# Attention outputs computed transposed, with probabilities scaled before they are turned

## The chip, the cores and the metric

The kernel runs on one NeuronCore of a Trainium2 chip, in float32 throughout. The metric is the device time of one execution in microseconds (us), as a median over runs. The engines named below are TensorE (PE; its weight loads are PEld), VectorE (DVE), ScalarE (ACT), GpSimd (POOL) and SyncE (SP, which issues the DMAs). Each engine works through a queue of its own in program order, and the queues meet only at semaphores.

## The reference

Two layers are computed for 256 tokens of width 1024. The first is a hybrid layer: a gated delta rule branch with 4 heads of 128, and a sparse attention branch with 8 heads of 64 in two groups of 4 that share keys and values. The second is a Hyena and Fourier mixer followed by a mixture of 32 experts. The change concerns the sparse attention branch of the first layer. Per block of 128 queries it computes

```python
p_cmp = jnp.where(vis, jax.nn.softmax(jnp.where(vis, sc, NEG_INF), axis=-1), 0.0)
o_cmp = jnp.einsum('bgrqn,bgnd->bqgrd', p_cmp.astype(vc.dtype), vc)
...
o_sel = sum(jnp.einsum('bgrqk,bgqkd->bqgrd', p_sel[..., s * SEL_BLOCK:(s + 1) * SEL_BLOCK],
                       vs_flat[flat[..., s]]) for s in range(n_top))
...
o_win = jnp.einsum('bgrqk,bkgd->bqgrd', p_w.astype(vw.dtype), vw)
return gb[..., 0:1] * o_cmp + gb[..., 1:2] * o_sel + gb[..., 2:3] * o_win
...
merged = (jax.nn.sigmoid(merge_a) * jnp.einsum('bse,ed->bsd', o_a, w_branch_gdn)
          + jax.nn.sigmoid(merge_b) * jnp.einsum('bse,ed->bsd', o_b, w_branch_nsa))
```

With 256 tokens every visible block is selected, and the window of 512 covers all tokens, so selected and window attention are both plain causal attention over the tokens so far, with keys and values of their own.

## The kernel before

The program is written out by hand for each engine, with no scheduler: a loop in each engine's function issues that engine's share, and waits on named semaphores. In the stretch that matters two pieces of work are interleaved. The delta rule inverts a triangular matrix in six levels (lines 935 to 955) and then runs four chunks of 64 tokens (lines 971 to 995), where the state of a chunk depends on the one before. Between its steps every engine calls `attention_step(t)` with the same t, from 0 to 25. What a step contains differs by engine, and may be nothing. Steps 0 to 11 lie between the levels, 12 to 19 at the chunks, and 20 to 25 after them, around the projection of the delta rule's output (`project_branch(0, ...)`, line 1004).

Steps 0 to 7 make the compressed attention. There are at most 16 compressed blocks, so the probabilities of one query block for 8 heads are one tile of 128x128 (`p_cmp`). DVE masks them (line 1966), PE turns them (step 6), ACT copies the turned tile out (`p_cmpT`), and PE multiplies it with `v_cmp` (line 884), a block-diagonal tile of 8 heads by 64 columns, so that tokens stand on the partitions. DVE scales the result by gate and softmax sum as it copies it into `o_nsa` (line 1973).

Steps 8 to 25 make selected and window attention as eight jobs, `JOBS`: block b, kind, and half of the heads (4 heads). Jobs 0 to 3 have b = 0 and 128 keys, jobs 4 to 7 have b = 1 and 256 keys. The steps of job q are:

- PE `job_scores(q)` (line 910): four matmuls into two banks, in the step before the previous job's turn.
- DVE `job_maxima(q)` (lines 1993 to 1998): mask, row maximum, and its negative.
- ACT `job_exp(q)` (line 1515): four exponentials, with row sums into `soft`.
- PE `job_turn(q)` (line 921): 4 or 8 transposes of 128x128 into banks 6 and 7, at step 10 + 2q. It waits for the exponentials and for `o_job_out` of job q - 1, since bank 7 is shared.
- ACT copies the turned tile out (line 1505) and then starts `job_exp(q + 1)`.
- PE `job_output(q)` (line 930), at step 11 + 2q: for each head and block of keys one matmul with the turned probabilities as the weights (128x128) and 64 columns of values streaming, into bank 7. `job_scores(q + 2)` follows it.
- DVE `job_out(q)` (lines 2007 to 2014), also at step 11 + 2q: reciprocal of the sums, times gate, then the bank times this factor into `o_part` and `o_part` added into `o_nsa`; `job_maxima(q + 2)` follows.

In a chunk DVE's own work is the new state (line 2056) and the new values (line 2062), which PE's next chunk needs; both stand in DVE's queue around the attention steps.

After the last job PE turns `o_nsa` (8 transposes of 128x128, lines 1021 and 1022), ACT copies the result into `obT`, and PE projects it with `project_branch(1, obT, ...)`. The loads of the weights that come later wait in SP's queue for PE to finish with the ring slots they go into.

An fp32 matmul stands in the trace as two MATMUL records, so a group "x8" is four matmuls of the program.

## Time and profile before

| what | us |
|---|---|
| median of 3 runs (1109.92 to 1111.61) | 1110.99 |
| the profiled execution's own time | 1107.76 |
| its span, first to last instruction | 1105.8 |
| PE busy | 958.3 (87%) |
| DVE busy | 489.1 (44%) |
| ACT busy | 235.3 (21%) |

The page of the profile gives busy time for each engine, 40 slices of the span, and the chain of work that ended last: followed back from the last instruction, at each step to what released it. The stretch of the change lies between 163 and 272 us from the span's start. In the timelines, "[0.53 <-PE ps L953]" is idle time of the engine just before the row and what ended it.

### The profile page before, as it was taken

To read this page: it belongs to the slowest core of one execution; us is meant where nothing else is said; L and a number is where in the kernel's file an instruction comes from. 1 tells how busy PE (TensorE), PEld (TensorE's weight loads), DVE (VectorE), ACT (ScalarE), POOL (GpSimd) and SP (SyncE) were. 2 spreads that over 40 slices of the span, in tenths; PEclk is the share of its full clock that TensorE was granted. 3 is DMA by queue.
4 is the path that set the end of the run, shared out by engine and by line. 5 is a ranking of instruction groups with operands and counts; after the bars stand their busy time and mean duration, and the time that the engine had idled before them with its cause. 6 is when DMAs were issued, how large, how long until landed. Compare 5 with 4: busy or idle time off the path is not lost.

```text
span 1105.8 us, 19262 instructions
## 1 busy us (share of the span) xinstructions
PE 958.3 (87%) x8112; PEld 647.0 (59%) x8112; DVE 489.1 (44%) x1232; ACT 235.3 (21%) x475; POOL 4.7 (0%) x11
## 2 busy tenths in 40 slices
PE   7999999999999999999998988867766677776666
PEld 6986558764489999544685555434433344443433
DVE  4892926653385565557238464312222222221222
ACT  2016113351121111002111032312122221122122
POOL 0100000000000000000000000000000000000000
PEclk9999999989999999999999989978888888888888
DMA  9744432013344444745006468999999999999996
GB/s 367 277 153 153 152 122 110 1 57 132 134 152 153 153 167 191 291 152 197 32 1 276 161 257 374 426 430 428 428 428 428 428 429 429 427 428 428 429 429 264
DMA packets 25965, 289.58 MB, mean 262 GB/s; under 512 B 2968, under 2 KB 4601, under 8 KB 7993
## 3 DMA queue, kind: packets, MB, share of 16 engines
q1 hardware_dynamic: 25912, 288.83, 64.1%
q8 instruction: 40, 0.66, 0.2%
q14 instruction: 13, 0.10, 0.0%
HBM read 287.77 MB, written 1.05 MB: 261 GB/s over the span
## 4 chain that ended last, share of the span: by engine, by line
PE 58%; DMA 30%; DVE 6%; issue 3%; ACT 1%; SPq 1%; ACTq 0%; DVEq 0%
DMA sb_ring<-w_exp 30%; PE ps L1107 11%; PE ps L406 7%; PE ps L743 6%; PE ps L1145 6%; PE ps L705 4%; PE ps L1199 3%; PE ps L1039 3%; PE ps L1008 2%; PE ps L1093 1%; PE ps L732 1%; PE ps L1209 1%; PE ps L1183 1%; PE ps L930 1%; DMA sb_ring<-w_in 1%
## 5 line engine op out<-in xcount | busy, mean ns | idle before, releaser
L406 PE MATMUL ps<-sb_ring,sb_own 128*32 128x256 f32 x1984 | 160.9, 495 | 112.7 <-DMA sb_ring<-w_exp 112.1
L406 PEld LDWEIGHTS ps<-sb_ring,sb_own 128*32 128x32 f32 x1984 | 89.9, 141 | 183.1 <-issue 166.9
L2469 DVE TENSOR_TENSOR sb_own<-sb_own,ps 128x128 f32<-128x128 f32 x32 | 9.2, 288 | 321.0 <-ACT sb_own L1656 321.0
L1107 PE MATMUL ps<-sb_nsa,sb_ring 128*128 128x128 f32 x640 | 74.7, 275 | 0.0
L1107 PEld LDWEIGHTS ps<-sb_nsa,sb_ring 128*128 128x128 f32 x640 | 73.1, 192 | 0.0
L426 PE MATMUL ps<-sb_ring,sb_own 128*32 128x256 f32 (+1 forms) x1024 | 61.8, 383 | 6.3 <-DVE sb_own L2469 5.3
L705 PE MATMUL ps<-sb_ring,sb_hT 128*128 128x512 f32 (+1 forms) x160 | 63.6, 555 | 0.0
L1667 ACT ACTIVATE sb_own<-ps 128x256 f32<-128x256 f32 x32 | 12.3, 385 | 219.8 <-PE ps L406 219.8
L1107 PE MATMUL ps<-sb_hT,sb_ring 128*128 128x128 f32 x480 | 56.9, 275 | 0.0
L1107 PEld LDWEIGHTS ps<-sb_hT,sb_ring 128*128 128x128 f32 x480 | 55.3, 192 | 0.1
L426 PEld LDWEIGHTS ps<-sb_ring,sb_own 128*32 128x32 f32 x1024 | 30.9, 111 | 33.2 <-issue 12.4
L705 PEld LDWEIGHTS ps<-sb_ring,sb_hT 128*128 128x128 f32 x160 | 30.2, 190 | 30.8 <-issue 29.2
L1199 PE MATMUL ps<-sb_hT,sb_ring 128*128 128x256 f32 x192 | 42.1, 379 | 0.0
L1145 PE MATMUL ps<-sb_ring,sb_raw 128*128 128x512 f32 x86 | 42.0, 592 | 0.0
L1663 ACT ACT_TABLE_LOAD x31 | 39.8, 1283 | 0.5
L1199 PEld LDWEIGHTS ps<-sb_hT,sb_ring 128*128 128x128 f32 x192 | 36.4, 190 | 5.8 <-issue 1.0
L441 PE MATMUL ps<-sb_own 32*128 32x256 f32 (+1 forms) x528 | 36.7, 393 | 0.6 <-ACT sb_own L1674 0.6
L389 PE MATMUL ps<-sb_merge,sb_own 128*32 128x256 f32 x512 | 34.2, 379 | 0.5 <-DVE sb_own L454 0.5
L1674 ACT ACTIVATE sb_own<-ps 128x256 f32<-128x256 f32 x31 | 11.9, 384 | 103.1 <-PE ps L426 99.9
L1591 ACT ACTIVATE sb_raw<-ps 128x256 f32<-128x256 f32 x30 | 11.5, 384 | 87.5 <-PE ps L1107 87.5
L1039 PE MATMUL ps<-sb_ring,sb_hT 128*128 128x512 f32 x64 | 28.4, 597 | 0.2 <-ACT sb_hT L1558 0.2
L1145 PEld LDWEIGHTS ps<-sb_ring,sb_raw 128*128 128x128 f32 x86 | 16.3, 190 | 20.6 <-issue 20.6
(532 smaller groups left out, 1453.8 us busy)
## 6 DMA issues: line engine op xcount, KB each, us to landing
sb_ring<-w_exp SPq DMA_DIRECT2D x91, 2048.0 KB, 22.1
sb_ring<-w_in SPq DMA_DIRECT2D x13, 2048.0 KB, 7.9
sb_ring<-w_gu SPq DMA_DIRECT2D x11, 2048.0 KB, 7.9
sb_ring<-w_dn SPq DMA_DIRECT2D x10, 1024.0 KB, 6.6
sb_ring<-w_out SPq DMA_DIRECT2D x4, 2048.0 KB, 8.0
sb_ring<-w_branch SPq DMA_DIRECT2D x2, 2048.0 KB, 8.0
sb_ring<-w_in SPq DMA_DIRECT2D x2, 1024.0 KB, 8.2
sb_ring<-cmp_w SPq DMA_DIRECT2D x1, 2048.0 KB, 8.0
```

The lines of the kernel that those rows point to most:

```text
L389: m = pe.matmul(ps[group(j), 0, 0:256], pick[par][:, b, :], xn[:, b, j * 256:(j + 1) * 256], start=(b == 0), stop=(b == NB - 1))
L406: m = pe.matmul(ps[group(j), 2, 0:256], hgT[:, k, :], w[j // 2][k][:, (j % 2) * 256:(j % 2 + 1) * 256], start=(k == 0), stop=(k == KT - 1))
L426: m = pe.matmul(out[group(q), pieces, :], actT[:, f, :], w[:, pieces, f, q, :], start=(f == 0), stop=(f == 3))
L441: m = pe.matmul(acc[:, q, b, at], pickT[par][group(q), b, :], down_part[group(q), at], start=False, stop=stop, skip_group_check=True)
L705: m = pe.matmul(ps[:, (n + 2) % 4, 0:width], hT[:, k, b * P:(b + 1) * P], w[:, k, 0:width], start=(k == 0), stop=(k == KT - 1))
L743: m = pe.matmul(out[:, i * P:(i + 1) * P] if c < 3 else out, lhs, right[:, k, :], start=start and i == 0 and k == 0, stop=(k == KT // 2 - ...
L1008: m = pe.matmul(ps[:, 4 * br + 2 * b + half, :], src[:, k, b * P:(b + 1) * P], w[:, k, half * BANK:(half + 1) * BANK], start=(k == 0), sto ...
L1039: m = pe.matmul(ps[:, 4 + 2 * b + half, :], hT[:, k, b * P:(b + 1) * P], w[:, k, :], start=(k == 0), stop=(k == KT - 1))
L1107: m = pe.matmul(out[:, i, :], w[:, k, i * P:(i + 1) * P], h[:, k, :], start=start and i == 0 and k == 0, stop=(k == KT // 2 - 1), skip_gro ...
L1145: m = pe.matmul(ps[:, SUM_BANK[j], :], *terms[j], start=(n == 0), stop=(n == N_FC - 1), skip_group_check=True)
L1199: m = pe.matmul(ps[:, hyena_bank(n), i * T:(i + 1) * T], w[:, k, (ct % 4) * P:(ct % 4 + 1) * P], hT[:, k, :], start=(k == 0), stop=(k == K ...
L1663: act.activation(stat[:, 15:16], cols[:, C_EPS:C_EPS + 1], ACT.Silu)
```

## The change

The outputs of all three attentions are now computed with the features on the partitions and the tokens in the columns, in the layout that `project_branch` reads.

- Values become the weights of the matmul and turned probabilities the streaming operand. In `job_output` the two groups' values (64 columns each) stand in two column groups of the array, and write partitions 0 to 63 and 64 to 127 of bank 7; each matmul streams two heads, 256 columns. The matmuls per job go from 4(b + 1) of 64 columns to 2(b + 1) of 256.
- For the compressed part, `v_cmp` is ordered by (r, g, d), made by two DVE instructions, and line 884's two matmuls of 512 columns become eight of 128.
- A factor per token can no longer be applied after the product, where tokens are in the columns. So DVE multiplies the probabilities by gate over sum before PE turns them: once for `p_cmp`, and in a new function `job_scale(q)` for each job. PE's turn waits for `probs_scaled` instead of `probs_ready`. `job_scale(q + 1)` stands ahead of `job_out(q)` in DVE's queue.
- `job_out` is one addition from the bank into `o_nsaT`.
- The final transposes, ACT's two copies into `obT` and their semaphores are gone. The rows of `w_branch_nsa` are reordered on the host.

```diff
-                        m = pe.matmul(ps[:, 4 + b, :], p_cmpT[:, b, :], v_cmp.rearrange("p h d -> p (h d)"), start=True, stop=True)
+                        for r in range(NSA_R):
+                            m = pe.matmul(ps[:, 4 + b, r * P:(r + 1) * P], v_cmp[:, r].rearrange("p g d -> p (g d)"), p_cmpT[:, b, :], start=True, stop=True)
...
-                pe.wait_ge(sig("probs_ready"), q + 1)
+                pe.wait_ge(sig("probs_scaled"), q + 1)
...
-                for h in range(4):
-                    for kb in range(b + 1):
-                        m = pe.matmul(ps[:, 7, h * NSA_D:(h + 1) * NSA_D], probsT[:, h * (b + 1) + kb, :],
-                                      nsa[:, kb, 14 + 4 * kind + h // 2, :], start=(kb == 0), stop=(kb == b))
+                by_head = probsT[:, 0:4 * (b + 1), :].rearrange("p (h k) t -> p h k t", h=4)
+                for kb in range(b + 1):
+                    for g in range(NSA_G):
+                        m = pe.matmul(ps[g * NSA_D:(g + 1) * NSA_D, 7, 0:2 * P], nsa[:, kb, 14 + 4 * kind + g, :],
+                                      by_head[:, 2 * g:2 * g + 2, kb, :], start=(kb == 0), stop=(kb == b))
...
+            project_branch(0, oaT, 1, 1)
             pe.wait_ge(sig("o_nsa_ready"), 1)
             for b in range(NB):
-                transposes(4 + b, [o_nsa[:, b, n * P:(n + 1) * P] for n in range(4)], "ob_turned")
-            project_branch(0, oaT, 1, 1)
-            pe.wait_ge(sig("ob_ready"), NB)
-            for b in range(NB):
                 for half in range(2):
-                    project_branch(1, obT, b, half)
+                    project_branch(1, o_nsaT, b, half)
...
-            for b in range(NB):
-                act.wait_ge(sig("ob_turned"), b + 1)
-                act.activation(obT[:, :, b * P:(b + 1) * P], ps[:, 4 + b, :].rearrange("p (h t) -> p h t", t=P), ACT.Copy)\
-                   .then_inc(sig("ob_ready"), 1)
...
-                    dve.tensor_tensor(v_cmp, spread(ps[:, 4, 128:192], 1, NSA_H), spread(cols[:, C_BLK:C_BLK + NSA_H], 2, NSA_D), ALU.mult)\
-                       .then_inc(sig("kv_cmp_ready"), 1)
+                    for g in range(NSA_G):
+                        ins = dve.tensor_tensor(v_cmp[:, :, g, :], spread(ps[:, 4, 128:192], 1, NSA_R),
+                                                spread(cols[:, C_BLK + g * NSA_R:C_BLK + (g + 1) * NSA_R], 2, NSA_D), ALU.mult)
+                    ins.then_inc(sig("kv_cmp_ready"), 1)
...
-                    dve.tensor_tensor(p_cmp, p_cmp, spread(vis[:, 0], 2, NSA_H), ALU.mult).then_inc(sig("p_cmp_ready"), 1)
+                    dve.tensor_tensor(p_cmp, p_cmp, spread(vis[:, 0], 2, NSA_H), ALU.mult)
...
+                    dve.tensor_tensor(p_cmp, p_cmp, spread(total, 3, CMP_STRIDE), ALU.mult).then_inc(sig("p_cmp_ready"), 1)
...
                     job_maxima(t - 8)
+                    if t == 9:
+                        job_scale(0)
                 elif t > FIRST_TURN and (t - FIRST_TURN) % 2:
                     q = (t - FIRST_TURN) // 2
+                    if q + 1 < N_JOB:
+                        job_scale(q + 1)
                     job_out(q)
...
-            def job_out(q):
+            def job_scale(q):
...
+                p = probs[q % 2][:, 0:4 * nk].rearrange("p (h n) -> p h n", n=nk)
                 dve.wait_ge(sig("probs_ready"), q + 1)
                 link(dve.reciprocal(sums, sums))
                 link(dve.tensor_tensor(by_group, by_group, gate, ALU.mult))
+                dve.tensor_tensor(p, p, spread(sums, 2, nk), ALU.mult).then_inc(sig("probs_scaled"), 1)
+
+            def job_out(q):
...
                 dve.wait_ge(sig("o_job_made"), q + 1)
-                dve.tensor_tensor(o_part, ps[:, 7, 0:256].rearrange("p (g r d) -> p g r d", g=NSA_G, d=NSA_D), spread(by_group, 3, NSA_D), ALU.mult)\
-                   .then_inc(sig("o_job_out"), 1)
+                into = o_nsaT[:, 2 * half:2 * half + 2, b * P:(b + 1) * P]
+                ins = dve.tensor_tensor(into, into, ps[:, 7, 0:2 * P].rearrange("p (r t) -> p r t", t=P), ALU.add)
+                ins.then_inc(sig("o_job_out"), 1)
                 dve.wait_ge(sig("o_job_out"), q + 1)
-                into = job_heads(o_nsa[:, b, :], half)
-                ins = dve.tensor_tensor(into, into, o_part, ALU.add)
```

Three places in the queues show what moves. The lines of the change are those of its own file. First DVE's queue at steps 9 to 11, before: `job_maxima(1)` in the first three rows, the last level of the inverse in the fourth, then `job_out(0)` and the mask of `job_maxima(2)`.

```order
L1994 TENSOR_TENSOR sb_ring<-ps,sb_squares 128x512 [waits scores_made]
L1997 TENSOR_REDUCE sb_soft<-sb_ring 128x4 [waits scores_out]
L1998 TENSOR_SCALAR sb_soft<-sb_soft 128x4 [waits dve_chain]
L2037 TENSOR_TENSOR sb_own<-sb_own,ps 128x256 [waits inverse_ready,step_made] x2
L2007 RECIPROCAL sb_soft<-sb_soft 128x4 [waits probs_ready]
L2008 TENSOR_TENSOR sb_soft<-sb_soft,sb_ctl 128x4 [waits dve_chain]
L2010 TENSOR_TENSOR sb_ring<-ps,sb_soft 128x256 [waits o_job_made,dve_chain]
L2014 TENSOR_TENSOR sb_hT<-sb_hT,sb_ring 128x2x128 [waits o_job_out]
L1994 TENSOR_TENSOR sb_ring<-ps,sb_squares 128x512 [waits scores_made,dve_chain]
```

The same place of the change:

```order
L1991 TENSOR_TENSOR sb_ring<-ps,sb_squares 128x512 [waits scores_made]
L1994 TENSOR_REDUCE sb_soft<-sb_ring 128x4 [waits scores_out]
L1995 TENSOR_SCALAR sb_soft<-sb_soft 128x4 [waits dve_chain]
L2006 RECIPROCAL sb_soft<-sb_soft 128x4 [waits probs_ready]
L2007 TENSOR_TENSOR sb_soft<-sb_soft,sb_ctl 128x4 [waits dve_chain]
L2008 TENSOR_TENSOR sb_ring<-sb_ring,sb_soft 128x512 [waits dve_chain]
L2038 TENSOR_TENSOR sb_own<-sb_own,ps 128x256 [waits inverse_ready,step_made] x2
L2006 RECIPROCAL sb_soft<-sb_soft 128x4 [waits probs_ready]
L2007 TENSOR_TENSOR sb_soft<-sb_soft,sb_ctl 128x4 [waits dve_chain]
L2008 TENSOR_TENSOR sb_ring<-sb_ring,sb_soft 128x512 [waits dve_chain]
L2015 TENSOR_TENSOR sb_hT<-sb_hT,ps 128x2x128 [waits o_job_made]
L1991 TENSOR_TENSOR sb_ring<-ps,sb_squares 128x512 [waits scores_made,o_job_out]
```

`job_scale(0)` now stands between `job_maxima(1)` and the last level, `job_scale(1)` ahead of `job_out(0)`, and one of `job_out`'s two wide instructions is gone.

Second DVE's queue from the third chunk's new values (L2062) to the mask of job 5, before:

```order
L2062 TENSOR_TENSOR sb_own<-sb_own,ps 64x512 [waits uw_ready,ws_made,state_ready]
L2007 RECIPROCAL sb_soft<-sb_soft 128x4 [waits probs_ready]
L2008 TENSOR_TENSOR sb_soft<-sb_soft,sb_ctl 128x4 [waits dve_chain]
L2010 TENSOR_TENSOR sb_ring<-ps,sb_soft 128x256 [waits o_job_made,dve_chain]
L2014 TENSOR_TENSOR sb_hT<-sb_hT,sb_ring 128x2x128 [waits o_job_out]
L1993 COPY sb_ring<-ps 128x4x128 [waits scores_made,dve_chain]
```

And in the change, where L2008 is the first scale of a job with 256 keys:

```order
L2063 TENSOR_TENSOR sb_own<-sb_own,ps 64x512 [waits uw_ready,ws_made,state_ready]
L2006 RECIPROCAL sb_soft<-sb_soft 128x4 [waits probs_ready]
L2007 TENSOR_TENSOR sb_soft<-sb_soft,sb_ctl 128x4 [waits dve_chain]
L2008 TENSOR_TENSOR sb_ring<-sb_ring,sb_soft 128x1024 [waits dve_chain]
L2015 TENSOR_TENSOR sb_hT<-sb_hT,ps 128x2x128 [waits o_job_made]
L1990 COPY sb_ring<-ps 128x4x128 [waits scores_made,o_job_out]
```

What follows the new values is now job 4's scaling, 1024 wide, and only then job 3's output leaves the bank.

Third PE's queue from the last level's product (L942) to `job_scores(2)`, before:

```order
L942 MATMUL ps<-sb_own 64x64 x7
L921 MATMUL ps<-sb_squares,sb_ring 128x128 [waits probs_ready]
L921 MATMUL ps<-sb_squares,sb_ring 128x128 x3
L953 MATMUL ps<-sb_own 64x64 [waits mid_ready]
L953 MATMUL ps<-sb_own 64x64 x7
L953 MATMUL ps<-sb_own 64x64 [waits mid_ready]
L953 MATMUL ps<-sb_own 64x64 x7
L930 MATMUL ps<-sb_nsa,sb_hT 128x64 [waits probsT_ready]
L930 MATMUL ps<-sb_nsa,sb_hT 128x64 x3
L910 MATMUL ps<-sb_ring 128x128 [waits scores_out]
```

And in the change:

```order
L941 MATMUL ps<-sb_own 64x64 x7
L919 MATMUL ps<-sb_squares,sb_ring 128x128 [waits probs_scaled]
L919 MATMUL ps<-sb_squares,sb_ring 128x128 x3
L952 MATMUL ps<-sb_own 64x64 [waits mid_ready]
L952 MATMUL ps<-sb_own 64x64 x7
L952 MATMUL ps<-sb_own 64x64 [waits mid_ready]
L952 MATMUL ps<-sb_own 64x64 x7
L929 MATMUL ps<-sb_hT,sb_nsa 64x256 [waits probsT_ready]
L929 MATMUL ps<-sb_hT,sb_nsa 64x256
L908 MATMUL ps<-sb_ring 128x128 [waits scores_out]
```

PE's order is the same; the turn waits for the scaling instead of the exponentials, and the output is two matmuls instead of four.

## Rows read from the trace of the kernel before

**Rows 1.** The page: chain of work that ended last, shares by engine.

```profile
PE 58%; DMA 30%; DVE 6%; issue 3%; ACT 1%; SPq 1%; ACTq 0%; DVEq 0%
```

**Rows 2.** Waits of SP's queue: line, waited for, us in total, times, longest.

```profile
SPq L596 <- PE ps L1199: 72.4, 1, 72.4
```

**Rows 3.** PE's timeline, levels 3 to 5: start, us, instruction, idle before it.

```profile
180.53 0.44 PE L687 MATMUL ps<-sb_squares,sb_ring 128*128 128x128 f32 x2
...
182.96 1.98 PE L884 MATMUL ps<-sb_ring 128*128 128x512 f32 x4
...
190.11 1.34 PE L942 MATMUL ps<-sb_own 64*64 64x64 f32 x32 [0.43 <-DVE sb_own L2037]
191.38 0.66 PE L921 MATMUL ps<-sb_squares,sb_ring 128*128 128x128 f32 x4
...
193.05 1.10 PE L930 MATMUL ps<-sb_nsa,sb_hT 128*128 128x64 f32 x8
```

**Rows 4.** DVE's timeline, steps 5 and 9.

```profile
180.05 0.42 DVE L1966 TENSOR_TENSOR sb_ring<-sb_ring,sb_vis 128x256 f32<-128x256 f32 x1
180.40 0.24 DVE L1967 RECIPROCAL sb_soft<-sb_soft 128x16 f32<-128x16 f32 x1
180.67 0.25 DVE L1969 TENSOR_TENSOR sb_soft<-sb_soft,sb_ctl 128x8 f32<-128x8 f32 x2
...
191.98 0.17 DVE L1998 TENSOR_SCALAR sb_soft<-sb_soft 128x4 f32<-128x4 f32 x1
```

**Rows 5.** The chain in order of time: start, us, what.

```profile
240.92 6.96 PE ps L1008 x16
247.88 1.73 PE ps L930 x16
...
253.10 0.87 PE ps L687 x8
...
324.64 125.06 PE ps L1107 x1120
```

**Rows 6.** DVE's timeline, first and third chunk.

```profile
202.45 0.69 DVE L2062 TENSOR_TENSOR sb_own<-sb_own,ps 64x512 f32<-64x512 f32 x1 [1.24 <-issue]
203.18 0.18 DVE L2007 RECIPROCAL sb_soft<-sb_soft 128x4 f32<-128x4 f32 x1
...
203.59 0.42 DVE L2010 TENSOR_TENSOR sb_ring<-ps,sb_soft 128x256 f32<-128x256 f32 x1
...
217.54 0.69 DVE L2062 TENSOR_TENSOR sb_own<-sb_own,ps 64x512 f32<-64x512 f32 x1 [1.77 <-issue]
```

**Rows 7.** PE's timeline, chunks and the jobs after them.

```profile
204.16 0.63 PE L921 MATMUL ps<-sb_squares,sb_ring 128*128 128x128 f32 x4
...
210.74 1.13 PE L910 MATMUL ps<-sb_ring 64*128 64x256 f32 x8
...
219.48 1.10 PE L921 MATMUL ps<-sb_squares,sb_ring 128*128 128x128 f32 x8
...
228.59 2.00 PE L930 MATMUL ps<-sb_nsa,sb_hT 128*128 128x64 f32 x16 [1.11 <-ACT sb_hT L1505]
...
232.66 1.78 PE L921 MATMUL ps<-sb_squares,sb_ring 128*128 128x128 f32 x8 [0.23 <-DVE sb_ring L2010]
...
238.95 1.97 PE L921 MATMUL ps<-sb_squares,sb_ring 128*128 128x128 f32 x8
```

**Rows 8.** DVE's timeline, jobs 5 and 6.

```profile
231.61 0.17 DVE L2072 TENSOR_SCALAR sb_small<-sb_small 128x8 f32<-128x8 f32 x1
...
235.90 1.23 DVE L2076 TENSOR_TENSOR sb_silu_z<-sb_silu_z,sb_small 128x1024 f32<-128x1024 f32 x1
```

**Rows 9.** ACT's timeline, the end of job 7's exponentials.

```profile
238.71 0.19 ACT L1515 ACTIVATION_READ_ACCUMULATOR sb_ring<-sb_ring,sb_soft 128x1 f32 x1
```

**Rows 10.** Windows: from:to, length, each engine busy (instructions), PE clock, DMA, GB/s.

```profile
232.00:234.00 2.00, 1.76 (x10) 1.37 (x8) 1.90 (x5) 0.95 (x2) 0.00 (x0) 0.50 0.00 0
...
238.00:240.00 2.00, 2.00 (x11) 1.80 (x10) 0.86 (x4) 1.71 (x5) 0.00 (x0) 0.50 0.00 0
```

More of the change, by code:

```diff
@@ L222, in two_layer_program @@
         kcT = unit[7][:, 192:224].rearrange("p (g n) -> p g n", g=NSA_G)
-        v_cmp = unit[7][:, 256:768].rearrange("p (h d) -> p h d", d=NSA_D)
+        v_cmp = unit[7][:, 256:768].rearrange("p (r g d) -> p r g d", g=NSA_G, d=NSA_D)
         p_cmp = unit[7][:, 768:1024].rearrange("p (b h n) -> p b h n", b=NB, n=CMP_STRIDE)
@@ L226, in two_layer_program @@
         probsT = hT_flat[:, 0:1024].rearrange("p (h n) -> p h n", n=P)
-        o_nsa = hT_flat[:, 1024:2048].rearrange("p (b n) -> p b n", b=NB)
-        obT = own[:, 3, :].rearrange("p (h t) -> p h t", t=T)
+        o_nsaT = hT_flat[:, 1024:2048].rearrange("p (r t) -> p r t", t=T)
         JOBS = [(b, kind, half) for b in range(NB) for kind in range(2) for half in range(2)]
@@ L234, in two_layer_program @@
         OUTPUTS_TURNED = 2 * (N_LEVEL + N_CHUNK) + 4
-        job_heads = lambda flat, half: flat.rearrange("p (g r d) -> p g r d", g=NSA_G, r=NSA_R)[:, :, 2 * half:2 * half + 2, :]
         gatedT = ctx.enter_context(nc.sbuf_tensor("sb_gatedT", [P, 2, FC // P, T], F32))[:]
@@ L1970, in attention_step @@
                     link(ins)
+                    dve.tensor_tensor(p_cmp, p_cmp, spread(total, 3, CMP_STRIDE), ALU.mult).then_inc(sig("p_cmp_ready"), 1)
                 elif t == 7:
                     dve.wait_ge(sig("o_cmp_made"), 1)
-                    dve.tensor_tensor(o_nsa.rearrange("p b (h d) -> p b h d", d=NSA_D),
-                                      ps[:, 4:6, :].rearrange("p b (h d) -> p b h d", d=NSA_D), spread(total, 3, NSA_D), ALU.mult)\
+                    dve.tensor_copy(o_nsaT.rearrange("p r (b t) -> p b r t", b=NB), ps[:, 4:6, :].rearrange("p b (r t) -> p b r t", r=NSA_R))\
                        .then_inc(sig("o_cmp_out"), 1)
@@ L2008, in job_out @@
                 link(dve.tensor_tensor(by_group, by_group, gate, ALU.mult))
+                dve.tensor_tensor(p, p, spread(sums, 2, nk), ALU.mult).then_inc(sig("probs_scaled"), 1)
+            def job_out(q):
+                b, kind, half = JOBS[q]
                 dve.wait_ge(sig("o_job_made"), q + 1)
-                dve.tensor_tensor(o_part, ps[:, 7, 0:256].rearrange("p (g r d) -> p g r d", g=NSA_G, d=NSA_D), spread(by_group, 3, NSA_D), ALU.mult)\
-                   .then_inc(sig("o_job_out"), 1)
+                into = o_nsaT[:, 2 * half:2 * half + 2, b * P:(b + 1) * P]
+                ins = dve.tensor_tensor(into, into, ps[:, 7, 0:2 * P].rearrange("p (r t) -> p r t", t=P), ALU.add)
+                ins.then_inc(sig("o_job_out"), 1)
                 dve.wait_ge(sig("o_job_out"), q + 1)
-                into = job_heads(o_nsa[:, b, :], half)
-                ins = dve.tensor_tensor(into, into, o_part, ALU.add)
                 if q == N_JOB - 1:
-                    ins.then_inc(sig("o_nsa_ready"), 1)
-                else:
-                    link(ins)
+                    dve.sem_inc(sig("o_nsa_ready"), 1)
             def level_off(n, b):
@@ L2648, in _layout @@
     out["cmp_w2"] = np.stack([f("cmp_w2_k")[0], f("cmp_w2_v")[0]], 1)
-    out["w_branch"] = np.stack([tiles(f("w_branch_gdn")[0]), tiles(f("w_branch_nsa")[0])])
+    out["w_branch"] = np.stack([tiles(f("w_branch_gdn")[0]), tiles(f("w_branch_nsa")[0].reshape(NSA_G, NSA_R, NSA_D, D).transpose(1, 0, 2, 3).reshape(DH2, D))])
     out["w_out"] = f("w_out")[0].reshape(KT, P, 2, BANK).transpose(2, 1, 0, 3)
```

2 lines of the change are left out of this document (1 added, 1 removed).

## Prediction

> **What bounds the kernel now.** I read the chain of work that ended last first, by engine [rows 1]: PE holds 58% of it and DMA 30%. Taken in order of time, it shows where each holds: the stretch of the change and the feed-forward layer behind it are PE's, the latter as 125.06 us of one line without a break [rows 5]; the DMA share belongs to the expert weights at the end. Whether lateness in our stretch reaches the end is then a question of what starts the expert loads. SP's queue stood 72.4 us at their first issue until PE had made a product of the second layer [rows 2]. So the loads start when PE allows it, and a microsecond lost or won before that moves all that follows. Second I read the timelines of PE, DVE and ACT in the stretch itself. PE works nearly back to back through levels and chunks, so a saved PE microsecond counts there only as long as no wait takes its place. The waits decide: in the first chunk DVE ends the new values at 203.14 and PE turns the next job at 204.16, just behind DVE's factor and product [rows 6, 7]. DVE is as close behind PE there as PE is behind DVE, and this is where the change adds DVE work.
>
> **The compressed part.** DVE ends the gates' product at 180.92 [rows 4]; the new product over 128x256 costs 0.42, as the masking of the same tile does, and with a hand-off of 0.04 on either side the turn may start at 181.42 instead of 180.53 [rows 3, 4]: **+0.89**. Behind the waiting turn stand the products of level 3 on PE, and DVE waits for those, so nothing covers it. Making `v_cmp` in two halves: each 0.42 instead of one of 0.69, and an instruction with no link lets the next start 0.07 before its end (180.05 to 180.40) [rows 4, 6], so 0.42 + 0.42 - 0.07 - 0.69 = **+0.08**. The product with it goes from 4 records in 1.98 [rows 3] to 16 of 128 columns. At 125.06 / 1120 = 0.112 each [rows 5] they take 1.79; at the pace of the transposes, 0.87 / 8 = 0.109, the same, and at worst their own 0.63 / 4 = 0.158, which is the short turn's with its end [rows 7], they take 2.5. I take **0**, by the long run of line 1107, and keep -0.1 to +0.6. Copying out instead of scaling out is the same instruction over the same 1024 columns from the same banks; I cost it at nothing, and nothing has to hide it.
>
> **The first turn.** Before, PE turns job 0 at 191.38, straight behind level 5 [rows 3]: the exponentials are long done. Now the turn waits for `job_scale(0)`, and that stands in DVE's queue behind `job_maxima(1)`, which ends at 192.15 [rows 4]. Reciprocal and gate take 0.41 (203.18 to 203.59) [rows 6]. The new product over 128x512 does not occur before; line 2062 with as many columns takes 0.69 and line 2076 with 1024 takes 1.23 [rows 6, 8], and both ends of the bound lie close (two 256s at 0.42 less an overlap give 0.77). So the turn may start at 192.15 + 0.04 + 0.41 + 0.69 + 0.04 = 193.33: **+1.95**. Queued behind it on PE are the last products of the inverse, and DVE, ACT and the chunks wait for those.
>
> **The outputs on PE.** Two matmuls of 256 columns in two column groups have no row before. The nearest is line 910 at 64x256: the same columns, two tiles of the array in turn (row groups there), 8 records in 1.13 [rows 7]. If the two groups did not overlap at all, the price is that of full matmuls: 6.96 / 16 = 0.435 for 512 columns [rows 5], so 0.22 for 256: 0.87 for a short job and 1.74 for a long one. Full overlap is half of that. I take line 910's: 0.57 for 4 records, and 1.06 for 8 without the end of the last, because it is the same size and also two tiles. Job 0's output lies on PE's path, which runs unbroken from there to turn 1: 1.10 [rows 3] to 0.57, **-0.53**.
>
> A rule that speaks against it: the Trainium skill, TensorEngine Tiling (Array Packing), Tiling Modes, Key Properties, says that a change of tiling mode drains the engine, and the change puts column-tiled matmuls between untiled turns. The rows show one such change already, level 5's 64x64 tiles ending at 191.45 and the untiled turn starting at 191.38, before that end [rows 3], so no drain is to be seen. By the rule the overlap of 0.07 would be lost at both ends of two outputs on the path, 0.28 more; by the row nothing.
>
> **The turns of jobs 1 to 5.** In each chunk the order on DVE is now: new values, reciprocal and gate of job q + 1, its scaling, then job q's addition out of bank 7 (0.42, one instead of two), and only then may PE turn job q + 1. From the end of the new values that is 0.04 + 0.41 + 0.69 - 0.07 + 0.42 + 0.04 = 1.53 for 512 columns and 2.07 for 1024. Before, the gap was 1.02 at the first chunk (203.14 to 204.16) and 1.25 at the third (218.23 to 219.48) [rows 6, 7]; the second stands like the third. So: first **+0.51**, second 1.53 - 1.25 = **+0.28**, third, with job 4's 1024 columns, 2.07 - 1.25 = **+0.82**. The outputs of jobs 1 to 3, shorter on PE, win nothing: PE waits at the turn behind them in any case. At turn 5 there is no chunk product behind DVE and PE had work up to the turn; the saved output and the longer scaling about cancel: **0**.
>
> **The turns of jobs 6 and 7.** After job 6's maxima DVE has the delta rule's output to do, until 231.78 [rows 8]. Job 6's scaling then follows, and job 5's addition: 231.78 + 2.07 = 233.85, where PE turned at 232.66 [rows 7]: **+1.19**. Job 7's exponentials end at 238.90 [rows 9] and PE turned 0.05 later, at 238.95 [rows 7]; now 238.90 + 2.07 = 240.97: **+2.02**. PE has nothing else ahead of that turn: the projections stand behind it in its queue.
>
> **The end.** Job 7's output stands between projections and no longer waits for DVE: 16 records in 1.73 [rows 5] become 8 in 1.06, **-0.67**. The 8 records of the final turn fall away, 0.87 in the chain [rows 5]: **-0.87**. ACT's two copies ran beside projections; their end wins nothing. Job 7's addition now has a whole projection (3.5 us, 8 of line 1008's records) to hide behind.
>
> **The sum**, against the profiled execution's own 1107.76 (span 1105.8): 0.89 + 0.08 + 1.95 - 0.53 + 0.51 + 0.28 + 0.82 + 1.19 + 2.02 - 0.67 - 0.87 = **+5.67**. The median of the three runs, 1110.99, lies 3.2 above the profiled one; I add the difference to the median: **1116.7**.
>
> **The clock** is the unknown in it. The granted clock was 0.50 at 232 to 234 and again at 238 to 240 [rows 10]; the first came after PE had sat idle 1.11 us ahead of job 5's output, and the turns 6 and 7 took 1.78 and 1.97 instead of 1.10 [rows 7]. The sum keeps both drops. At full clock the two turns give back 0.68 + 0.87 = 1.55, so +4.1. But the change lengthens PE's waits (about 2 us at the first turn, about 1 in each chunk, over 2 at the seventh), and a wait of 1.1 us went ahead of a drop before. A further drop is worth about 0.7 per microsecond of PE work under it, by the turns; I allow up to four such microseconds, +3.
>
> **The rivals.**
> *Hidden scaling.* If DVE were done with each scaling before PE came to the turn, PE's savings would all show: 0.53 x 4, (2.00 - 1.13) x 3 [rows 7], 0.67 and 0.87, together 6.3 us: 1104.7, faster. DVE's share of 44% speaks for it. It is decided at the first turn: DVE must have scaled by 191.45, and it is in job 1's maxima until 192.15. The share is an average; here the scaling stands between two waits.
> *No overlap of the column groups.* Then the outputs on the path cost 0.30 and 0.68 more: 1117.7. For it: no 128x64 pair of this size is in the rows. Against it: the row groups of line 910 do overlap.
> *Swallowed lateness.* The expert loads might have slack that takes up 5 us: 1111.0. Against it stands SP's wait on PE [rows 2].
> *A cascade of clock drops* through the chunks, where PE works only between waits: beyond +10, over 1121.
>
> **How the numbers follow.** Forecast as summed 0.70; no overlap 0.10; swallowed 0.09; hidden 0.06; cascade 0.05. The range holds the first two: from full clock (+4.1, less 0.3 for full overlap, less 0.9 for the spread of the runs, rounded out) **1113.0**, to no overlap with further drops (+5.7 + 1.0 + 3.0, rounded out) **1121.0**; left out are 0.20. A measurement of this kernel can tell about 0.2% (2.2 us) from no change. Slower: 0.70 + 0.10 + 0.05 = **0.85**; same **0.09**; faster **0.06**.
>
> **What would show it.** In the changed profile PE should wait for DVE ahead of nearly every turn: about 2 us at job 0, about 1 in each chunk, some 3 at job 6, over 2 at job 7; the scaling rows should read 0.69 and 1.23; line 929's rows about 0.57 and 1.1; the final transposes absent. The first projection should start some 7 us later than 240.7, of which 1.5 are won back by 272. If PE idles at the turns only on ACT, or the scaling rows are half as long, the sum is wrong from the first turn on; if the stretch is late as summed and the end is not, it was swallowed.

## The result and the profile after

The changed kernel takes 1119.51 us (median of 4 runs, 1117.4 to 1121.38), the kernel before 1110.58 us (4 runs). The ratio is 1.0076, with an interval from 1.0059 to 1.0094. The forecast was 1116.7 us and slower; the time lies inside its range.

The profiled execution of the changed kernel took 1119.56 us with a span of 1117.7 us. From the page and from the waits of SP's queue come the two lines that answer to [rows 1] and [rows 2]:

```profile
PE 55%; DMA 30%; DVE 8%; issue 4%; ACT 1%; SPq 1%; ACTq 0%; DVEq 0%
```

```profile
SPq L593 <- PE ps L1195: 72.4, 1, 72.4
```

DVE has gone from 6% to 8% of the chain that ends last, PE from 58% to 55%. SP still waits 72.4 us for PE at the first expert load: the loads simply start later.

PE's timeline of the changed kernel shows where that comes from. The columns are start, us, instruction, and in brackets the idle time ahead of it and what ended it. Line 919 is the turn of a job, 929 its output, 1007 a projection.

```profile
183.79 0.44 PE L684 MATMUL ps<-sb_squares,sb_ring 128*128 128x128 f32 x2 [0.92 <-DVE sb_ring L1964]
...
186.21 2.05 PE L882 MATMUL ps<-sb_ring 128*128 128x128 f32 x16
...
196.53 0.66 PE L919 MATMUL ps<-sb_squares,sb_ring 128*128 128x128 f32 x4 [1.76 <-DVE sb_ring L2008]
197.11 1.15 PE L952 MATMUL ps<-sb_own 64*64 64x64 f32 x32
198.19 0.65 PE L929 MATMUL ps<-sb_hT,sb_nsa 128*64 128x256 f32 x4
198.77 0.71 PE L908 MATMUL ps<-sb_ring 64*128 64x128 f32 x8
...
203.25 0.66 PE L919 MATMUL ps<-sb_squares,sb_ring 128*128 128x128 f32 x4
...
209.57 0.63 PE L919 MATMUL ps<-sb_squares,sb_ring 128*128 128x128 f32 x4 [1.44 <-DVE sb_hT L2015]
...
219.93 0.63 PE L919 MATMUL ps<-sb_squares,sb_ring 128*128 128x128 f32 x4 [0.27 <-DVE sb_hT L2015]
...
228.59 1.06 PE L919 MATMUL ps<-sb_squares,sb_ring 128*128 128x128 f32 x8 [1.55 <-DVE sb_hT L2015]
...
235.48 1.06 PE L919 MATMUL ps<-sb_squares,sb_ring 128*128 128x128 f32 x8 [0.86 <-DVE sb_hT L2015]
...
242.59 1.94 PE L919 MATMUL ps<-sb_squares,sb_ring 128*128 128x128 f32 x8 [2.78 <-DVE sb_hT L2015]
...
251.13 1.07 PE L919 MATMUL ps<-sb_squares,sb_ring 128*128 128x128 f32 x8 [1.62 <-DVE sb_hT L2015]
252.04 7.03 PE L1007 MATMUL ps<-sb_ring,sb_own 128*128 128x512 f32 x16
259.00 1.08 PE L929 MATMUL ps<-sb_hT,sb_nsa 128*64 128x256 f32 x8
...
282.49 7.13 PE L1035 MATMUL ps<-sb_ring,sb_hT 128*128 128x512 f32 x16 [0.16 <-ACT sb_hT L1549]
```

Ahead of seven of the eight turns of jobs stands a wait for DVE; in the kernel before only turn 6 had one, of 0.23 us [rows 7] (1.01 us in a second trace, told of below). DVE's timeline shows what PE waits for: the scaling (line 2008) and job_out's addition (line 2015).

```profile
183.31 0.43 DVE L1964 TENSOR_TENSOR sb_ring<-sb_ring,sb_soft 128x256 f32<-128x256 f32 x1
...
195.78 0.69 DVE L2008 TENSOR_TENSOR sb_ring<-sb_ring,sb_soft 128x512 f32<-128x512 f32 x1
...
209.00 0.42 DVE L2015 TENSOR_TENSOR sb_hT<-sb_hT,ps 128x256 f32<-128x256 f32 x1
...
217.76 0.68 DVE L2063 TENSOR_TENSOR sb_own<-sb_own,ps 64x512 f32<-64x512 f32 x1 [5.31 <-issue]
218.36 0.16 DVE L2006 RECIPROCAL sb_soft<-sb_soft 128x4 f32<-128x4 f32 x1
...
218.75 0.69 DVE L2008 TENSOR_TENSOR sb_ring<-sb_ring,sb_soft 128x512 f32<-128x512 f32 x1
219.37 0.41 DVE L2015 TENSOR_TENSOR sb_hT<-sb_hT,ps 128x256 f32<-128x256 f32 x1
...
225.63 0.69 DVE L2063 TENSOR_TENSOR sb_own<-sb_own,ps 64x512 f32<-64x512 f32 x1 [2.05 <-issue]
...
226.77 1.23 DVE L2008 TENSOR_TENSOR sb_ring<-sb_ring,sb_soft 128x1024 f32<-128x1024 f32 x1
```

The late scaling at 218.75 us stands behind 5.31 us in which DVE was idle. Job 3's exponentials, which ACT had ended at 212.75 us, were long done by 217.76, but the scaling stands in DVE's queue behind the new values of the chunk (line 2063), and these wait for PE. PE pays for it with 0.27 us at turn 3; at turn 4, where DVE was idle for 2.05 us and the scaling is twice as wide, it pays 1.55.

**What of the difference belongs to the change.** The two profiled executions differ by 11.8 us (11.9 from first to last instruction), the medians by 8.9. For this I call **the stretch** the time from the end of the last projection ahead of the levels (line 705 before, 702 after) to the start of the first group of projections behind the branches (line 1039 before, 1035 after). It takes 111.54 us before (161.21 to 272.75) and 119.31 us after (163.18 to 282.49): **+7.77**. Ahead of it lie +1.97 us, and the programs are the same there. They are one group at the very start, in the kernel before, in the changed one, and in a second trace of the kernel before:

```profile
9.96 7.14 PE L732 MATMUL ps<-sb_own,sb_ring 128*128 128x256 f32 x32 [1.24 <-DMA sb_ring<-w_in]
```

```profile
10.07 9.01 PE L729 MATMUL ps<-sb_own,sb_ring 128*128 128x256 f32 x32 [1.63 <-DMA sb_ring<-w_in]
```

```profile
10.81 8.75 PE L732 MATMUL ps<-sb_own,sb_ring 128*128 128x256 f32 x32 [0.96 <-DVE sb_own L1727]
```

With 8.75 us in the second trace of the kernel before, and 8.65 us or more in every other trace of these experiments, the 7.14 us of the first were luck. The rest, 2.2 us, comes behind the stretch (last section).

### The profile page after: what moved, and what is told of

Same layout as the page of the kernel before. It is cut to its first block, busy times and chain, and to the rows that moved or that the text cites. A ratio compares the mean times of both kernels' runs of the same rounds, so it can differ in the third digit from the quotient of the medians.

```text
span 1117.7 us, 19167 instructions
## 1 busy us (share of the span) xinstructions
PE 959.2 (86%) x8068; PEld 642.9 (58%) x8068; DVE 493.5 (44%) x1234; ACT 234.2 (21%) x473; POOL 4.7 (0%) x11
## 4 chain that ended last, share of the span: by engine, by line
PE 55%; DMA 30%; DVE 8%; issue 4%; ACT 1%; SPq 1%; ACTq 0%; DVEq 0%
DMA sb_ring<-w_exp 30%; PE ps L1103 11%; PE ps L403 7%; PE ps L740 5%; PE ps L1141 5%; PE ps L702 4%; PE ps L1195 3%; PE ps L1035 3%; PE ps L1007 2%; PE ps L729 1%; PE ps L1089 1%; PE ps L1205 1%; PE ps L1179 1%; PE ps L1261 1%; DMA sb_ring<-w_in 1%
## 5 line engine op out<-in xcount | busy, mean ns | idle before, releaser
L1665 ACT ACTIVATE sb_own<-ps 128x256 f32<-128x256 f32 x31 | 11.9, 384 | 101.2 <-PE ps L423 98.1
```

## The experiments

Nine kernels were run beside the two, and each of the two once more for a second trace. The table has the medians, the ratio to the kernel before, which is taken against runs of that kernel made beside each, and the stretch of the profiled execution (one trace each, but for the first two); "early" and "halves" are told below.

| kernel | median us (runs) | ratio to before | stretch us |
|---|---|---|---|
| before | 1110.58 (4) | 1 | 111.54; again 111.32 |
| after | 1119.51 (4) | 1.0076 [1.0059, 1.0094] | 119.31; again 119.37 |
| e1 without the scalings | not comparable | | 107.49 |
| e2 scalings, old layout | 1120.66 (6) | 1.0094 [1.0079, 1.0110] | 122.41 |
| e3 scalings early | 1113.76 (6) | 1.0043 [1.0026, 1.0059] | 112.09 |
| e4 after, with filler | 1116.78 (6) | 1.0067 [1.0055, 1.0079] | 115.91 |
| e5 early, in halves | 1110.38 (12) | 0.9994 [0.9981, 1.0007] | 112.62 |
| e6 and copied in halves | 1109.86 (12) | 1.0002 [0.9993, 1.0012] | 110.45 |
| e8 and four moves | 1110.27 (12) | 0.9996 [0.9984, 1.0007] | 109.27 |
| e9 and filler | 1106.90 (11) | 0.9972 [0.9958, 0.9985] | 108.55 |
| b9 before, with filler | 1111.48 (12) | 0.9998 [0.9986, 1.0010] | 111.79 |

### Is it the scaling, or the transposed products?

The theory was the prediction's: scaling moved ahead of the turn, between two waits. The rival was that the transposed products are what costs. e1 takes the scalings out of the changed kernel, e2 puts them alone into the kernel before.

```diff
-                pe.wait_ge(sig("probs_scaled"), q + 1)
+                pe.wait_ge(sig("probs_ready"), q + 1)
...
-                dve.tensor_tensor(p, p, spread(sums, 2, nk), ALU.mult).then_inc(sig("probs_scaled"), 1)
```

> The changed kernel without its two wide scalings: the exponentials of the compressed branch and of the eight jobs are turned as they are, and the outputs stay unscaled (this leaves out a part of the computation: the division by the sums and the gate). The transposed products and the two column groups stay. Theory, the loss is the time that the scalings take between an exponential that has come and the turn that waits for it: every term of the sum but the products' own goes away, so the branch keeps the savings of 0.53, 0.67 and 0.87 us and drops the scaling of the outputs after each product: 5 to 6 us under the kernel before, 1104.5 to 1106 us. Rival, the loss sits in the transposed products (the column groups, the values' halves): the time stays above the kernel before, 1113 to 1119 us. If both carry a part, it comes out between, near 1110.

The run as a whole (1140.84 us) says nothing: with other values the second layer's router shares out the tokens otherwise, and three more expert loads and one more turn of an expert stand at the end of the program. The lines of the page for e1 and for the changed kernel:

```profile
L403 PE MATMUL ps<-sb_ring,sb_own 128*32 128x256 f32 x2048 | 166.4, 496 | 126.4 <-DMA sb_ring<-w_exp 125.8
...
sb_ring<-w_exp SPq DMA_DIRECT2D x94, 2048.0 KB, 22.0
```

```profile
L403 PE MATMUL ps<-sb_ring,sb_own 128*32 128x256 f32 x1984 | 162.4, 498 | 113.8 <-DMA sb_ring<-w_exp 113.2
...
sb_ring<-w_exp SPq DMA_DIRECT2D x91, 2048.0 KB, 22.2
```

I had not thought of that when I wrote the expectation. The stretch lies ahead of the router and can be compared: 107.49 us, 4.1 under the kernel before (5 to 6 were expected) and 11.8 under the changed one. The transposed layout (its products, one wide DVE instruction fewer for each output, no final transposes) wins time; the scalings cost all that is lost and more.

e2 has the scalings, their waits and, since nothing is left to scale behind it, a single addition for each output; products and final transposes are those of before:

```diff
-                pe.wait_ge(sig("probs_ready"), q + 1)
+                pe.wait_ge(sig("probs_scaled"), q + 1)
...
+                dve.tensor_tensor(p, p, spread(sums, 2, nk), ALU.mult).then_inc(sig("probs_scaled"), 1)
```

> The kernel before with nothing but the scalings moved: exponentials are multiplied by gate over sum ahead of the turn, at the same places in VectorE's order as in the changed kernel; products, layout of the outputs and the final transposes are those of before. Theory, the scaling's place is the loss: the time is that of the changed kernel, 1119.5 us, and up to 2.1 us more, since the savings of 0.53, 0.67 and 0.87 us are absent; 1118 to 1122 us. Rival, the transposed products are the loss: about the kernel before, 1109 to 1112 us.

1120.66 us. Four of its turns wait for DVE, turn 0 for the same 1.76 us as in the changed kernel, turn 6 for 2.14 instead of 2.78:

```profile
196.79 0.66 PE L921 MATMUL ps<-sb_squares,sb_ring 128*128 128x128 f32 x4 [1.76 <-DVE sb_ring L2015]
...
245.46 1.06 PE L921 MATMUL ps<-sb_squares,sb_ring 128*128 128x128 f32 x8 [2.14 <-DVE sb_hT L2022]
```

The scaling by itself is shown to be the loss, and the rival falls in both runs. That e2's stretch is even 3.1 us longer than the changed kernel's isn't due to the old products alone: its second chunk too ran at a granted clock of 0.50, from 214 to 222 us.

### Is it the scaling, or where it stands?

e3 is the changed kernel with the same instructions in another order of DVE's queue: job 0's scaling ahead of job 1's maxima, those of jobs 2 to 4 ahead of the wait for a chunk's new values, job 7's behind the sum of output 6.

```diff
-                    job_maxima(t - 8)
                     if t == 9:
                         job_scale(0)
+                    job_maxima(t - 8)
...
+                    job_scale(c + 2)
                     dve.wait_ge(sig("ws_made"), c + 1)
```

> The changed kernel with the same scalings, but earlier in VectorE's order: job 0's ahead of job 1's maxima, those of jobs 2 to 4 ahead of the wait for a chunk's new weighted sums, job 7's behind the output of job 6; those of the compressed branch and of jobs 1, 5 and 6 stay. The work is the same, only the order changes. Theory, what costs is that the scaling begins late although its exponentials are there (VectorE stood idle for 5.31 and 2.05 us ahead of two chunks' new values): turns 0, 2, 3, 4 and 7 wait no longer than in the kernel before, about 6 of the stretch's 7.8 us come back, and the time is 1110 to 1114 us. Rival, the scaling costs wherever it stands, because VectorE is full: 1118 us or more. Second rival, the loss is TensorE's clock: the order changes little unless the waits go, and a stretch at the granted clock 0.50 remains in the chunks with 1115 to 1118 us.

The stretch falls by 7.2 us to 112.09, the median by 5.8 to 1113.76. Its turns 0, 2, 4, 6 and 7:

```profile
195.24 0.66 PE L919 MATMUL ps<-sb_squares,sb_ring 128*128 128x128 f32 x4 [0.24 <-DVE sb_ring L2010]
...
207.69 0.63 PE L919 MATMUL ps<-sb_squares,sb_ring 128*128 128x128 f32 x4 [0.85 <-DVE sb_hT L2017]
...
222.84 1.06 PE L919 MATMUL ps<-sb_squares,sb_ring 128*128 128x128 f32 x8 [0.96 <-DVE sb_hT L2017]
...
236.84 1.06 PE L919 MATMUL ps<-sb_squares,sb_ring 128*128 128x128 f32 x8 [1.28 <-DVE sb_hT L2017]
...
244.15 1.09 PE L919 MATMUL ps<-sb_squares,sb_ring 128*128 128x128 f32 x8 [1.38 <-DVE sb_ring L2010]
```

Turn 0 waits 0.24 us instead of 1.76, turn 2 0.85 instead of 1.44, turn 6 1.28 instead of 2.78. So most of the loss in the stretch was the place in the queue and not the work: DVE is busy for 493.8 us, and for 493.5 in the changed kernel. Turns 2, 4 and 7 still wait, against the expectation, and two things limit the reading. Some 2.4 of the 7.2 us are the second chunk, which ran at full clock in this trace, and that isn't certain to recur (last section). And by the ratios, 1.0076 and 1.0043, only 3.7 us of 8.4 come back.

### What does the clock carry?

In the changed kernel the second chunk's products ran at half clock (a granted clock of 0.50, the level of 1.2 GHz; 1.00 is 2.4 GHz). Windows of the changed kernel and of the kernel before: from:to, length, busy us of PE, PEld, DVE, ACT and POOL, granted clock, DMA share, GB/s.

```profile
212.00:214.00 2.00, 2.00 (x8) 1.01 (x8) 0.45 (x2) 0.76 (x4) 0.00 (x0) 0.50 0.00 0
214.00:216.00 2.00, 2.00 (x8) 1.01 (x9) 0.00 (x0) 0.00 (x0) 0.00 (x0) 0.50 0.00 0
216.00:218.00 2.00, 2.00 (x12) 1.69 (x10) 0.24 (x1) 0.00 (x0) 0.00 (x0) 0.50 0.00 0
```

```profile
212.00:214.00 2.00, 2.00 (x16) 1.54 (x15) 1.97 (x3) 0.60 (x1) 0.00 (x0) 1.00 0.00 0
```

e4 puts products that nobody reads ahead of the turns' waits, so that PE is at work:

```diff
+                for _ in range((1, 0, 1, 0, 1, 0, 2, 1)[q]):
+                    pe.matmul(ps[:, 6, :], ident, squares[:, 0:4, :].rearrange("p n t -> p (n t)"), start=True, stop=True)
                 pe.wait_ge(sig("probs_scaled"), q + 1)
```

> The changed kernel with products that nobody reads, of 128x512 values into an otherwise free bank, put on TensorE ahead of the waits of turns 0, 2, 4, 6 (two) and 7, so that the engine works where it stood idle for 1.4 to 2.8 us. Theory, part of the loss (2.4 us of chunk 2, which ran at the granted clock 0.50 behind turn 2's wait, and some of the time behind turn 6) is the clock that falls after such an idle stretch: the rows of 212 to 218 us show a higher clock than 0.50, and the time falls by 2 to 3 us to 1116.5 to 1117.5 us. Rival, the drop has nothing to do with these waits: the clock 0.50 stays in the chunks and the time is 1119.5 us or, with the filler in the way, up to 2 us more.

Turn 2 comes no earlier, but PE was idle for only 0.39 us ahead of it, and the chunk runs at full clock:

```profile
209.65 0.63 PE L921 MATMUL ps<-sb_squares,sb_ring 128*128 128x128 f32 x4 [0.39 <-DVE sb_hT L2017]
```

```profile
212.00:214.00 2.00, 2.00 (x13) 1.13 (x12) 0.53 (x3) 0.84 (x5) 0.00 (x0) 1.00 0.00 0
214.00:216.00 2.00, 2.00 (x18) 1.42 (x19) 0.64 (x2) 0.00 (x0) 0.00 (x0) 1.00 0.00 0
```

The stretch is 3.4 us shorter. The median falls by 2.7 of the 8.9 us that the change costs, but by the ratios, 1.0076 and 1.0067, it is 1.0 us, and their intervals overlap. The rows show that the clock carried a part of the loss in the traces, 2.4 us of it in this chunk; how much it carries in the median isn't settled. That the drop is no chance of one trace is what the second trace of the changed kernel was for, and the second of the kernel before was for the 2 us ahead of the stretch:

> The changed kernel once more, for a second trace of it. Theory, the idle waits ahead of the turns bring the clock down: chunk 2's products (L985, L986, L992) run again at the granted clock 0.50, and the stretch takes 119.3 us give or take 1. Rival, that drop was chance: the chunk runs at full clock, the stretch takes about 117 us, near the 117.2 of the sum.

> The kernel before once more, for a second trace of it. In the first one the last projection group ahead of the stretch (16 products, L705) ended at 161.21 us, in the traces of the four other kernels, whose program is the same up to there, between 163.17 and 163.84 us; and the first trace was 2.3 us under the median of 11 runs. If the 2 us are chance, which the changed program has no part in, this trace ends that group at 163 to 164 us and the run takes about 1110 us, with the stretch from there to the second group of projections again near 111.5 us. If they belong to the kernel before, it ends again at 161.2 us.

The changed kernel took 1117.78 us, its stretch 119.37, and its second chunk again ran at 0.50, from 214 to 220 us; so did the products behind turn 0, from 198 to 200 us, which had run at full clock in the first trace. The kernel before took 1110.40 us; its projections ended at 163.66 us, its stretch took 111.32 us, and its second chunk ran at 1.00. Both expectations of chance and cause came out as the theories had it.

### What is left, and can the layout win?

e5 cuts the scaling of the 1024-wide jobs into halves by pairs of heads, e6 also lets ACT copy the turned halves one by one.

```diff
+                for part in ((slice(0, 2), slice(2, 4)) if b else (slice(0, 4),)):
...
+                    dve.tensor_tensor(p[:, part], p[:, part], spread(sums[:, part], 2, nk), ALU.mult).then_inc(sig("probs_scaled"), 1)
```

> The kernel with the scalings moved early, and for the four jobs of 128x1024 the scaling cut into two halves by pairs of heads: the first pair is scaled while ScalarE makes the second pair's exponentials, and TensorE turns the first pair while VectorE scales the second. Two more short instructions of VectorE per half (0.17 us each), the wide one 0.69 us instead of 1.22 us. Theory, what is left of the loss is the chain from the last exponential to the turn: it shrinks from 1.6 us to 1.1 us, and half of the turn (0.5 us) moves ahead of it, so that turns 5, 6 and 7 come 0.5 to 1 us earlier each; the stretch takes about 110 us instead of 112.1 us, the run 1110.5 to 1112.5 us. Rival, VectorE is full there, and the added instructions push back the maxima of the next job: the stretch stays at 112 us or grows by up to 1 us.

```diff
-                    act.wait_ge(sig("probs_turned"), q + 1)
...
+                    for i in range(n // 4):
+                        act.wait_ge(sig("probs_turned"), q + 1 + max(q - 4, 0) + i)
```

> As the kernel with halves, and ScalarE copies the turned halves one by one (two copies of 128x512, 0.60 us each, in place of one of 128x1024, 1.02 us), the first while TensorE turns the second half. Theory, the 1.11 us for which TensorE waits for that copy ahead of each output of jobs 5 to 7 shrink to about 0.7 us: another 1.2 us, the stretch about 109 us and the run 1109 to 1111 us, level with the kernel before or just under it. Rival, the next thing to be late is ScalarE or VectorE, and nothing moves against the kernel with halves.

Level with the kernel before, both. e5's stretch stayed at the 112 us of its rival, while its runs came out just under the range of its theory. In e5's trace the second chunk ran at half clock once more, behind a wait of 0.86 us, so its stretch of 112.62 does not show what the halves are worth; e6's 110.45 does, and is 1.5 above the 109 expected. A new wait had come: turn 6 waits 3.60 us, because the sum of output 5 stands behind both halves, and these behind the reduction of the other branch's squares. The row of e6, and the same turn in the next kernel, e8, where the turn comes in two halves:

```profile
236.08 1.44 PE L922 MATMUL ps<-sb_squares,sb_ring 128*128 128x128 f32 x8 [3.60 <-DVE sb_hT L2026]
```

```profile
231.81 0.66 PE L922 MATMUL ps<-sb_squares,sb_ring 128*128 128x128 f32 x4 [1.72 <-DVE sb_ring L2023]
```

e8 has four moves against that wait and three others (two of the four shown):

```diff
             dve.tensor_tensor(z_heads, o_gdn, z_heads, ALU.mult)
+            job_out(5)
+            job_scale(6)
...
+                    if n == 3 and b == 0:
+                        attention_step(6)
```

> As the kernel with halves and two copies, and four moves against the waits that its trace still shows ahead of turns: the turn of the compressed branch stands behind the first half of the following inverse products on TensorE (0.92 us waited); on VectorE the sums of outputs 1 and 3 stand ahead of the chunk's new values (0.85 and 0.42 us), that of output 4 between job 5's two halves (0.33 us), and job 6's scaling, with the sum of output 5, ahead of the reduction of the other branch's squares (1.2 of 3.60 us, of which the first projection sees at most 1.0). The work is the same. Theory, the loss and the gain are made of nothing but these waits: the stretch goes from 110.45 to about 107 us, the run to 1106 to 1108 us, under the kernel before by 0.2 to 0.4 per cent. Rival, other waits come in their place (the new values of chunks 1 and 3 late, job 7's exponentials late because VectorE is full between 228 and 240 us): the stretch stays at 109.5 to 110.5 us and the run at 1109 to 1111 us.

The stretch came to 109.27 us, not 107, and the median hardly moved. That is nearer the rival (109.5 to 110.5 and 1109 to 1111 us): another wait came in the place of the old one. Turn 6 now comes at 231.81 us and not at 236.08, but ACT's copy of it stands behind a small instruction of the other branch, and this waits 1.53 us for the reduction that was put behind the scaling; so PE waits 1.89 us ahead of output 6 (0.69 in e6). The half clock behind it stayed (0.50 from 236 to 242 us), and behind the stretch the trace shows 32 products at 8.86 us that take 7.17 us in the kernel before. e9 fills the waits ahead of these two places, with one product each ahead of turn 6 and of output 6 and two ahead of the 32 products; b9 has only these two, in the kernel before. They are, in both kernels:

```diff
+            for _ in range(2):
+                pe.matmul(ps[:, 6, :], ident, squares[:, 0:4, :].rearrange("p n t -> p (n t)"), start=True, stop=True)
             pe.wait_ge(sig("prod_ready"), since("prod_ready", 1))
```

> As the kernel without those waits, and products of 128x512 that nobody reads at three of TensorE's remaining waits: one ahead of turn 6 (1.72 us waited), one ahead of output 6 (1.89 us), and two ahead of the 32 products of the next stage (2.77 us), which took 8.86 us in its trace and 7.17 us in both traces of the kernel before. Theory, what the shorter stretch gained (109.3 against 111.3 and 111.5 us) was given back behind it, in part by those 32 products at a lower granted clock: they take about 7.2 us again, the half-clock products at 236 to 243 us get shorter, and the run takes 1107.5 to 1109 us, under the kernel before. Rival, the clock there falls whatever TensorE does in the wait: 8.86 us again and 1110 us.

> The kernel before with the same two idle products ahead of the 32 products of the next stage (2.77 us waited) and nothing else, so that a gain by this filler isn't put down to the changed layout. In both traces of the kernel before these 32 took 7.17 us, so nothing is to be had there: 1110 to 1111 us if those traces speak for the other runs; 1 to 1.7 us less if the lower clock strikes the kernel before too in most runs that left no trace.

The 32 products in e8, in e9 and in the first trace of the kernel before:

```profile
606.93 8.86 PE L1267 MATMUL ps<-sb_own,sb_hT 128*128 128x256 f32 x32 [2.77 <-DVE sb_hT L2368]
```

```profile
606.84 7.17 PE L1273 MATMUL ps<-sb_own,sb_hT 128*128 128x256 f32 x32 [1.04 <-DVE sb_hT L2374]
```

```profile
607.42 7.17 PE L1265 MATMUL ps<-sb_own,sb_hT 128*128 128x256 f32 x32 [2.77 <-DVE sb_hT L2345]
```

e9 takes 1106.90 us, a little less than expected, a ratio of 0.9972: 0.3% faster than the kernel before. From 190 to 258 us its granted clock is 1.00. The filler ahead of the 32 products gives the kernel before nothing (0.9998), so the gain is not that filler's alone. e9's stretch is 2.8 to 3.2 us shorter than in the two traces of the kernel before and in b9, and e8's, without any filler, is 2 to 2.5 us shorter. How much of this is the layout, and how much the better order and the two fillers in the stretch, is not shown: the kernel before was given neither, and it too runs a part of these turns at half clock (0.50 from 240 to 244 us in b9).

## Why the prediction was right, step by step

Offsets are starts of the changed kernel less those of the kernel before, less the 1.97 us ahead of the stretch; "step" is what each adds.

| start of | before | after | offset | step | forecast step |
|---|---|---|---|---|---|
| turn of the compressed part | 180.53 | 183.79 | 1.29 | 1.29 | 0.97 |
| turn 0 | 191.38 | 196.53 | 3.18 | 1.89 | 1.95 |
| turn 1 | 198.55 | 203.25 | 2.73 | -0.45 | -0.53 |
| turn 2 | 204.16 | 209.57 | 3.44 | 0.71 | 0.51 |
| turn 3 | 211.81 | 219.93 | 6.15 | **2.71** | 0.28 |
| turn 4 | 219.48 | 228.59 | 7.14 | 0.99 | 0.82 |
| turn 5 | 226.39 | 235.48 | 7.12 | -0.02 | 0 |
| turn 6 | 232.66 | 242.59 | 7.96 | 0.84 | 1.19 |
| turn 7 | 238.95 | 251.13 | 10.21 | 2.25 | 2.02 |
| first projection | 240.71 | 252.04 | 9.36 | -0.85 | 0 |
| projections behind the branches | 272.75 | 282.49 | 7.77 | -1.59 | -1.54 |

- **Compressed part.** The wait is 0.92, as reckoned (0.89), and the product with `v_cmp` behind it takes 2.05 instead of 1.98. The other 0.4 lies ahead of the wait and is scatter: from the start of the stretch to this turn it is 20.61 us here and 19.67 in the second trace of the changed kernel.
- **First turn, outputs, end.** 1.89, -0.45 and -1.59 against 1.95, -0.53 and -1.54. The scaling rows read 0.69 and 1.23, the outputs 0.65 (0.58 to the next product) and 1.08: line 910's price held, and without overlap the long output would have taken 1.74. The drain on a change of tiling mode, which the Trainium skill (TensorEngine Tiling (Array Packing), Tiling Modes, Key Properties) calls for, isn't to be seen here either: line 908 starts 0.58 us behind line 929's start, before its end. The ends of PE's rows are modelled, so a cost as small as that overlap of 0.07 us would not show.
- **Turns 2, 4 and 7** came 0.2 later each than summed. The hand-offs were taken at 0.04 between DVE and PE; at turn 2 the addition ends at 209.42 us and PE starts at 209.57.
- **Turn 3** is the term that was mis-sized: 2.71 instead of 0.28. The 2.4 more are chunk 2 at half clock. The prediction had seen that a wait may bring a drop, but let the sum keep the two drops of before, and put a further one into the range alone, at up to 3 us. That bound held. With the drop in the sum the stretch would have been forecast at +8.1, and +7.8 and +8.1 were measured (each trace of the changed kernel against its neighbour of the kernel before). That both come so near is in part luck: in the second pair the products at half clock behind turn 0 add 1.5 us to the step to turn 1, and the compressed part costs 0.07 instead of 1.29.
- **Turn 6** stands at 0.84 for 1.19: DVE comes to its scaling 0.29 us sooner after turn 5 than in the kernel before (5.10 us from the start of turn 5 to the end of line 2073, 5.39 to the same line before), which the sum held fixed. The -0.85 behind turn 7 is again the clock: the turn itself ran at full clock (1.07 us) and no longer at half (1.97).
- **Swallowed lateness** did not occur: SP waits the same 72.4 us, and from the projections to the end the kernels need 833.1 and 833.6 us before, 835.2 and 831.9 after.
- **Hidden scaling**, the rival on the other side, fails as the prediction said at the first turn. With the scalings taken out (e1) 4.1 us would have been won, not 6.3, because PE then waits elsewhere (1.92 us ahead of turn 6); and e9 gets some 3, with its fillers.
- **No overlap and a cascade of clock drops**, the other rivals, fail too: the long outputs took 1.08 us and not 1.74, and of the four chunks one fell to half clock. The median of 1119.51 us by itself would have fitted no overlap with further drops as well; the rows decide.

The median then came out 2.8 above the forecast: 2.1 of it is the stretch, and the remaining 0.7 is less than the runs scatter.

## What to carry to other kernels

Work that is moved ahead of a wait costs what its place in the queue makes of it: here an engine with 44% busy time lost 8 us, some 2.4 of them through the clock behind one wait, because the scaling stood behind other work, in part behind instructions that waited for the very engine that then waited for it. By ordering alone 7.2 us came back in the one traced execution, and 3.7 of 8.4 by the ratios of all runs. Put such work where its input is ready, not where the code around it reads well, and cut it where the consumer can start on a part. When a wait grows on a clocked engine, price the work behind it at the lower clock in the sum itself, with a chance, and not in the range alone.

## What the runs showed of the hardware that was not expected

**Which waits bring the clock down.** A wait of 1.44 us ahead of turn 2 was followed by half clock in both traces of the changed kernel. The 1.55 us ahead of turn 4 was not, in either. The 1.76 us ahead of turn 0 was followed by it in the second trace, and not in the first or in e2. With 0.84 to 0.86 us ahead of turn 2 the chunk ran at full clock in e3 and e6, and at half clock in e2 and e5. The length of the wait alone does not decide it; what does was not found.

**The 32 products behind the stretch** start after a wait of 2.8 us in all kernels without filler there. They took 7.17 us in the three traces of kernels with the old products (before twice, e2), and 8.82 to 8.86 us in six of eight traces with the transposed ones, though the program is the same from the projections on and they stand some 335 us later. With filler they took 7.17 us in both. Three against eight traces with nothing in the program to explain it: it may be chance, and is left open. It is worth 1.7 us, as much as two of the waits that the experiments removed, and without e9 the shorter stretch would not have shown in the time at all.
